# Attention: turning the probabilities two units behind their scores instead of one

**Profile.** One profiled execution on the slowest core, in us unless ns is written; L12 is line 12 of the kernel. 1 busy time (PEld: TensorE's weight loads), 2 busy tenths in 40 slices (PEclk: granted clock), 3 DMA queues, 4 the chain that ended last, 5 costly groups with the idle time before them and its releaser, 6 DMA issues.

```text
span 1862.7 us, 24455 instructions
## 1 busy us (share of the span) xinstructions
PE 1741.0 (93%) x9098; PEld 1190.4 (64%) x9098; DVE 862.7 (46%) x1396; ACT 651.1 (35%) x1005; POOL 0.5 (0%) x5
## 2 busy tenths in 40 slices
PE   6999998999999999999889889998998999898987
PEld 2777664898888888997658338843883388432323
DVE  6444878653333334645775219811981198100001
ACT  4223547352212222533464018701860087000001
POOL 0000000000000000000000000000000000000000
PEclk9999999999999999999999999999999999999998
DMA  9563900033233323335432799979997999899996
GB/s 367 173 220 112 363 23 12 22 115 91 67 103 113 95 63 104 102 113 185 190 124 91 299 409 409 370 311 409 408 363 295 409 409 364 315 409 410 410 409 261
DMA packets 128336, 443.20 MB, mean 238 GB/s; under 512 B 14688, under 2 KB 22624, under 8 KB 128224
## 3 DMA queue, kind: packets, MB, share of 16 engines
q1 hardware_dynamic: 128224, 441.68, 62.8%
HBM read 440.58 MB, written 1.05 MB: 237 GB/s over the span
## 4 chain that ended last, share of the span: by engine, by line
PE 72%; DMA 16%; DVE 6%; ACT 4%; issue 2%; SPq 1%; DVEq 0%; ACTq 0%
DMA ring<-in_moe 15%; PE bank L1513 7%; PE bank L1053 7%; PE bank L1052 7%; PE bank L1054 7%; PE bank L1554 5%; PE bank L1555 5%; PE bank L1556 5%; PE bank L993 3%; PE bank L994 3%; PE bank L995 3%; DVE region L2243 2%; DMA ring<-in_ada 1%; PE bank L1029 1%; PE bank L1436 1%
## 5 line engine op out<-in xcount | busy, mean ns | idle before, releaser
L1513 PE MATMUL bank<-ring,region 128*64 128x512 f32 x576 | 263.9, 599 | 33.8 <-DMA ring<-in_moe 31.8
L2591 DVE TENSOR_TENSOR w_lo<-ring,w_hi 128x1024 fp32r<-128x1024 f32 x198 | 235.9, 1222 | 17.1 <-ACT w_hi L1929 15.1
L1517 PE MATMUL bank<-ring,region 128*64 128x512 f32 (+1 forms) x576 | 232.9, 535 | 0.0
L1929 ACT ACTIVATE w_hi<-ring 128x1024 fp32r<-128x1024 f32 x198 | 207.1, 1059 | 51.1 <-PE bank L1556 50.6
L1513 PEld LDWEIGHTS bank<-ring,region 128*64 128x64 f32 x576 | 72.3, 137 | 189.7 <-issue 184.9
L1532 PE MATMUL bank<-ring,region 128*64 128x512 f32 x264 | 137.6, 613 | 21.9 <-DMA ring<-in_moe 20.1
L1651 ACT ACTIVATE f_hi<-ring 128x1024 fp32r<-128x1024 f32 x76 | 70.1, 943 | 243.5 <-PE bank L1054 243.5
L1052 PE MATMUL bank<-h_hi,ring_lo 128*128 128x512 f32 (+1 forms) x384 | 144.0, 375 | 1.5 <-DVE ring_lo L2036 1.5
L1053 PE MATMUL bank<-h_hi,f_hi 128*128 128x512 f32 (+1 forms) x384 | 144.4, 376 | 0.0
L1054 PE MATMUL bank<-h_lo,f_hi 128*128 128x512 f32 (+1 forms) x384 | 143.6, 374 | 0.0
L1534 PE MATMUL bank<-ring,region 128*64 128x512 f32 x264 | 140.8, 617 | 0.0
(11 more groups left out here) (374 smaller groups left out, 3317.8 us busy)
## 6 DMA issues: line engine op xcount, KB each, us to landing
ring<-in_moe SPq DMA_DIRECT2D x600, 512.0 KB, 10.1
ring<-in_ada SPq DMA_DIRECT2D x96, 512.0 KB, 7.6
ring<-in_ffn SPq DMA_DIRECT2D x60, 512.0 KB, 3.6
ring<-in_win SPq DMA_DIRECT2D x50, 512.0 KB, 4.7
ring<-in_wo SPq DMA_DIRECT2D x16, 512.0 KB, 8.8
x<-in_x SPq DMA_DIRECT2D x4, 1024.0 KB, 11.1
ring<-in_ffn SPq DMA_DIRECT2D x16, 192.0 KB, 2.4
out_x<-h SPq DMA_DIRECT2D x4, 256.0 KB, 2.5
```

What stands on the lines that cost most here:

```text
L1513: m = pe.matmul(bank[0:HALF, :], xe[:, k, :], s_left[:, c0:c0 + 512], start=(k == 0), stop=(k == KD - 1), tile_position=(0, 0))
L1517: m = pe.matmul(bank[HALF:P, 0:w], xe[:, k, :], s_right[:, c1:c1 + w], start=(k == 0), stop=(k == KD - 1), tile_position=(0, HALF))
L1929: act.activation(w_hi[:, n % PARTS, :], slab, ACT.Copy).then_inc(hi_made, 1)
L2591: dve.tensor_tensor(w_lo[:, n % PARTS, :], ring[:, raw % SLOTS, :], plain(w_hi[:, n % PARTS, :]), ALU.subtract).then_inc(lo_made, 1)
```

**Old kernel.**

| What | us |
|---|---|
| time, median of 3 runs (lowest, highest) | 1864.84 (1864.65, 1867.79) |
| profiled execution: its own time / its span | 1864.54 / 1862.7 |
| PE, DVE, ACT busy, whole span | 1741.0, 862.7, 651.1 |
| layer 0, units of the context, 286 to 302: PE, DVE, ACT busy of 16.0 | 10.31, 13.81, 13.70 |
| layer 0, latent units, 317.8 to 341: PE, DVE, ACT busy of 23.2 | 21.55, 18.16, 18.79 |
| layer 1, 960.6 to 983: PE, DVE, ACT busy of 22.4 | 18.76, 19.00, 17.52 |
| one pair's value product start to the next, layer 1 | 8.53, 8.63, 5.08 |
| copy of a unit's transposes: context 0.59, latent | 1.08 |
| VectorE's copy of an attention output | 0.42 |

**Task.**

```python
def block_attention(qn, qr, kn, kr, v):
    ...
    def one_block(blk):
        qn_b, qr_b = blk
        s = jnp.einsum('bqhd,bkhd->bhqk', qn_b, kn) + jnp.einsum('bqhr,bkr->bhqk', qr_b, kr)
        p = jax.nn.softmax(s.astype(F32) * MLA_SCALE, axis=-1)
        return jnp.einsum('bhqk,bkhd->bqhd', p.astype(v.dtype), v)
```

**Change tried.** The transposes of a unit, their copies and the value products come one step later in the plan and in the streams of TensorE, ScalarE and VectorE. So three units' probabilities are alive at a time; the third pair of rows is `msq` and `rstd`, two tensors of the norms that are idle in that stretch. The order of exponents, maxima and of the small splitting work stays, and the loops get one more step.

```diff
-        for i in range(len(units) + 2):
+        for i in range(len(units) + 3):
             if 0 < i < len(units):
                 for qb in range(2):
                     t.add(("s", L, i, qb), "act")
-            if i >= 3 and i % 2:
-                t.add(("pv", L, i // 2 - 1), "dve")
-            if 1 <= i <= len(units):
-                for kb2 in range(len(key_blocks(units[i - 1][1])) // 2):
-                    t.add(("pT", L, i - 1, kb2), "act")
+            if i >= 4 and i % 2 == 0:
+                t.add(("pv", L, i // 2 - 2), "dve")
+            if 2 <= i <= len(units) + 1:
+                for kb2 in range(len(key_blocks(units[i - 2][1])) // 2):
+                    t.add(("pT", L, i - 2, kb2), "act")
...
+        def prob_at(i, qb):
+
+            return prob[:, 2 * (i % 3) + qb, :] if i % 3 < 2 else (msq, rstd)[qb][:, :]
...
-                for i in range(len(units) + 2):
+                for i in range(len(units) + 3):
                     if 0 < i < len(units):
                         scores(i)
-                    if i >= 3 and i % 2:
-                        values(i // 2 - 1)
-                    if 1 <= i <= len(units):
-                        u = i - 1
+                    if i >= 4 and i % 2 == 0:
+                        values(i // 2 - 2)
+                    if 2 <= i <= len(units) + 1:
+                        u = i - 2
                         pe.wait_ge(prob_ready, n_prob0 + 2 * (u + 1))
...
-                                                     prob[:, 2 * (u % 2) + qb, k0:k0 + P], ident[:, :])
+                                                     prob_at(u, qb)[:, k0:k0 + P], ident[:, :])
...
-                for i in range(len(units) + 1):
+                for i in range(len(units) + 2):
                     if 0 < i < len(units):
                         exponents(i)
-                    if i >= 1:
-                        u = i - 1
+                    if i >= 2:
+                        u = i - 2
                         for k2 in range(len(key_blocks(units[u][1])) // 2):
                             bank = full(act, ("pT", L, u, k2))
...
-                    if L and i >= 2:
+                    if L and 2 <= i <= KD:
                         mix_high(1, LAT, i - 2)
...
-                    if i >= 3 and i % 2:
-                        hh, s = units[i - 3]
-                        bank = full(dve, ("pv", L, i // 2 - 1))
+                    if i >= 4 and i % 2 == 0:
+                        hh, s = units[i - 4]
+                        bank = full(dve, ("pv", L, i // 2 - 2))
                         o.sig(dve.tensor_copy(mix[:, hh // 2, seg(s)], bank[:, 0:SEG]), free["dve"])
...
-                    if L and i >= 3:
+                    if L and 3 <= i <= KD + 1:
                         mix_low(1, LAT, i - 3)
```

More of the change, by code:

```diff
@@ L1843, in exponents @@
                         nk = P * len(key_blocks(units[i][1]))
-                        o.sig(act.activation(prob[:, 2 * (i % 2) + qb, 0:nk], bank[:, 0:nk], ACT.Exp,
+                        o.sig(act.activation(prob_at(i, qb)[:, 0:nk], bank[:, 0:nk], ACT.Exp,
                                              bias=smax[:, 1, c:c + 1], scale=ATT_SCALE,
@@ L2340, in _ @@
                             nk = P * len(key_blocks(units[i][1]))
-                            v = prob[:, 2 * (i % 2) + qb, 0:nk]
+                            v = prob_at(i, qb)[:, 0:nk]
                             o.sig(dve.tensor_scalar(v, v, smax[:, 3, c:c + 1], None, ALU.mult), prob_ready)
```

**Effect.** The kernel needs nearly the same time, 0.43% more.

| What | before | after |
|---|---|---|
| time, us, median of 5 runs (lowest, highest) | 1864.84 (1862.75, 1867.79) | 1872.09 (1870.53, 1875.37) |
| ratio to before (95% interval) | | 1.0043 (1.0027 to 1.0058) |
| profiled execution: span, us | 1862.7 | 1870.3 |
| PE, DVE, ACT busy, us | 1741.0, 862.7, 651.1 | 1741.2, 863.0, 651.2 |
| layer 0: scores of unit 1 to last value products, us | 51.29 | 55.77 |

A forecast was written before the change was run, and what follows sets the result against it. The prediction took a VectorE-ScalarE ring, not TensorE's wait for probabilities, as layer 0's steady limit. Later attention ends of 3.5 us per layer, 7.0 less a 1.2 us lead, gave +5.8: 1870.5 us, 8 in 10 between 1867.0 and 1872.6.

The forecast's parts named there:

- the exponents keep their pace: Steady part of layer 0's attention: exponents keep their times after the change, two units taking 7.60 us.
- a ring between VectorE and ScalarE: Layer 0, steady part: maximum, two exponents, reciprocal, scaling, small VectorE work, next maximum set the pace, 7.60 us per two units.
- The time of the last but one value products: End of each layer's attention: they start 0.98 plus 0.14 us after the last exponents end, at 334.3 and 981.3.
- The lead of the exponents: First units of each layer: one ScalarE copy fewer ahead lets exponents run earlier, 0.8 us in layer 0, 0.4 in layer 1.
- The strongest other way: First units not ring-limited: exponents run ahead 3 us per layer, paying for the tail; 1865 us or less; no separate chance.
- the sum of 5.8 us: Whole kernel: 7.0 us of later attention ends, 3.5 per layer, less 1.2 us lead of the exponents.
- the old 5.08 us: Each layer's attention end: last transposes, copies and products after the last but one value products take 5.08 us as before.

**Why the forecast had the right direction and the order's cost, and was too low in the time.**

**The main cause.** The change costs time because in-order ScalarE does the copies of a unit's transposes behind the exponents of one more unit. In both layers the last but one value products therefore wait for the last unit's exponents plus one copy. TensorE has by then nothing left to do and stands idle for 2.04 us in layer 0 and 2.90 us in layer 1. This delay is 6.1 us for both layers together (2.89 and 3.24 us, read from a run with dummy products in the idle stretch that hold the clock up). With only the last three units of each layer put back to one step, all but 1.11 and 0.46 us of the two layers' loss was gone and the kernel took 1867.52 us, against 1865.68 for the kernel before beside it. With only the last three units at two steps and all others at one, it took 1876.28 us. The Trainium skill, in "TensorE: Matmul & The Clock Gate", section "Architectural detail: the array is 16× 32×32, not 1× 128×128", states that ScalarE and VectorE work strictly first in, first out. The trace agrees: transposes ready at 331.0 were copied only at 331.82, when the exponents that stood ahead had ended.

**That the exponents keep their pace: right. The reason given for it, a ring between VectorE and ScalarE without a step of the change: wrong where it was read.** Two latent units of layer 0 took 7.60 us before (exponents at 324.02 and 331.62) and 7.60 after (322.68 and 330.28). But the chain of waits in these units goes from the exponents (320.45 to 322.09) through ScalarE's copy, the value products (323.21), the transposes (325.15), the scores (326.18) and the maximum (327.07) to the next exponents at 328.05, 7.60 us in all. Three of these steps are moved by the change. They cost the same afterwards (value products 325.44, transposes 327.38, scores 328.41, exponents 330.28), since each pair of units still passes through the same steps in the same order. VectorE's own work was through only 0.09 us before the maximum at 327.07, so the ring of the forecast is nearly as long, and that its number came out is partly luck. What holds is that the change had nothing to relax there: the transposes in this chain stood directly behind the value products, with no wait for the normalised probabilities. In layer 1 the chain does go through reciprocal, scaling and maximum, as the forecast has it (968.08 to 969.71). The kernel before with nothing but the third pair of rows took 1865.37 us against 1865.68, so the rows had no part in it.

**The time of the last but one value products: right.** The forecast took the end of the last exponents, 0.98 us for the copies and 0.14 to the start, 1.12 us in all. Both layers measured 1.12 us (331.92 to 333.04, and 981.89 to 983.01).

**The lead of the exponents: the sign right, the size too large.** The estimate was 0.8 us in layer 0 and 0.4 in layer 1. Counted from the scores of unit 1, the last exponents ended 48.58 us later before and 48.30 after in layer 0, and 27.69 and 27.44 in layer 1: a lead of 0.28 and 0.25 us. The strongest other way, a lead of 3 us in each layer from transposes that no longer block, falls with it. So 0.67 us of the estimated lead was missing. A shorter end of layer 0 (4.78 us from the last but one to the last value products, for 5.08, when the clock is up) made good for 0.30 of it: before, a piece of ScalarE's small splitting work took 0.30 us between the copies of the last two units, and in layer 0 the change leaves it ahead of both. So the sum of 5.8 us is near the order's 6.1 because two misses partly cancel.

**That the end behind the last but one value products would be the old 5.08 us: wrong, and this is the step that failed.** In the first profile after the change it took 6.35 us in layer 0 and 6.52 in layer 1. The forecast made an idle stretch of 2 to 3 us for TensorE and gave it no price but its own length. Behind it the granted clock was on average 0.57 and 0.63 for 4 us, so that the sixteen products took 2.75 and 3.40 us for 1.95 and the transposes behind them in layer 0 began 0.21 us apart, where they begin 0.11 apart at the full clock. With dummy products in the idle stretch the same products took 1.95 us in both layers and the intervals were 4.78 and 5.08 us. That is 1.59 and 1.45 us more that was missing from the sum. In a second profile of the same kernel layer 0 paid again (2.97 us for the products) and layer 1 did not (1.95 us behind an idle 2.91 us), so the missing term is 1.6 to 3.0 us and differs from execution to execution. The Trainium skill, in "TensorE: Matmul & The Clock Gate", section "What's actually happening", says that the clock is set by how busy TensorE has been recently and that the point at which it rises at a kernel's start varies from run to run. The trace agrees with the first: with dummy products in the idle stretch the clock stayed at 1.00. For the fall, too, the profiles show a variation: 3.40 and 1.95 us behind the same wait.

**The range.** It reached up to 1872.6; the median of 1872.09 lies inside, and by the ratio the measurement stands at 1872.9. The order's 6.1 us and the clock's 1.6 to 3.0 give 7.7 to 9.2; measured were 7.25 us in the medians and 8.0 by the ratio. The two profiled spans differ by 7.6 us, though the two attention stretches in them lost 9.17, since these executions also differ outside: the first stretch starts 0.98 us sooner after the change (the granted clock of 276 to 282 us was 0.72 before and 1.00 after), the way between the layers is 1.53 us shorter, and the way from the last value products to the end is 0.94 us longer.

What stays open: why an idle 2.04 us in layer 0 was followed by a slow clock in every profile taken with this order in that layer (three of three), while an idle 2.91 us in layer 1 was not in one of two. The length of the idle stretch alone does not decide it: ahead of layer 1's first value products TensorE was idle for 2.15 us after the change, and there the granted clock stayed at 1.00.

**What to carry to other kernels.**

Before a consumer is moved back to hide a latency, look in the chain that sets the pace whether anything waits for that latency, and not only whether the consumer stands in the chain; if nothing waits, the steps that are moved only come later, and on an in-order engine the price is paid in the tail, as one more unit's work ahead of the last transfers. If depth helps in the middle, let it shrink to the old one ahead of the last units. And when a change opens an idle stretch of 2 to 3 us on TensorE, reckon with a slower clock behind it, here about 1.5 us each time that it came, and widen the range by it, as it does not come every time.

**What the runs showed of the hardware.**

The same kernel, with the same idle stretch of 2.9 us ahead of the same products, ran them at 3.40 us in one execution and at 1.95 us in another. In layer 0 an idle stretch of 2.04 us was followed by a fall of the clock to its lower level in three of three profiles, and the waits of 0.3 and 1.3 us of the kernel before in these places were not. Yet an idle stretch of 2.15 or 2.16 us ahead of layer 1's first value products was not followed by one in any of the four profiles that have it:

```profile
966.07 1.95 PE L1299 MATMUL bank<-region 128*64 128x256 f32 x16 [2.15 <-ACT region L1863]
```

The times scatter for other reasons too. The changed kernel's six later times lay over 9.2 us (1867.83 to 1877.04) and the ten with the idle stretches filled by dummy products within 2.4 us (1869.41 to 1871.85), but the kernel before, beside those ten, had times over 8.5 us in 25 runs (1861.57 to 1870.10) with no such idle stretch ahead of these products. So it is not shown that filling the idle stretches narrows the scatter.
